# Score corrections contracted over 64 rows instead of a zero-padded 128, in a two-layer attention trunk

### What is the reference?

```python
# layer 0: 128-query blocks see their own and the previous key block
scores = jnp.einsum('bnqkgd,bnskd->bnkgqs', q, kb).astype(jnp.float32) * scale
# layer 1: each 128-query block sees all keys up to its own, c = the two maps
s = jnp.einsum('bqhcd,bshcd->bhcqs', q_blk, k).astype(jnp.float32) * scale
```

### What does the change do?

The low part of k is stored without zeros: one 128 x 512 tile, with m = 0 on rows 0 to 63 and m = 1 on rows 64 to 127. The matmul of the third pass takes only the 64 rows `HALF[m]` of both operands. The memsets of the zeros and their semaphore go. The tiles `vT0` and `alibi1` move to addresses of their own.

```diff
-        kl0_t, e = place("k_lo_padded0", 2 * S, F32R, at=e)
+        kl0_t, e = place("k_lo0", S, F32R, at=e)
...
+        vT0_t, e = place("vT0", S, F32, at=e)
...
-        vT0_t, _ = place("vT0", S, F32, at=e)
...
-        kl1_t, e = place("k_lo_padded1", 2 * S, F32R, at=e)
+        kl1_t, e = place("k_lo1", S, F32R, at=e)
...
+        bias1_t, e = place("alibi1", S, F32, at=e)
...
-        bias1_t, e = place("alibi1", S, F32, at=region + 4 * (KD - 1) * S)
...
-        k_lo = [t[:, :].rearrange("p (m t) -> p m t", m=2) for t in (kl0_t, kl1_t)]
+        k_lo = [t[:, :] for t in (kl0_t, kl1_t)]
...
-            def pad_k_lo(l):
-
-                for m in range(2):
-                    nc.gpsimd.memset(k_lo[l][HALF[1 - m], m, :].bitcast(F32), 0.0).then_inc(k_lo_padded, 1)
-                    pool.wait_ge(k_lo_padded, 2 * l + m + 1)
-
-            pad_k_lo(0)
...
-            pad_k_lo(1)
...
             def k_lo_part(l, j):
                 dve.wait_ge(qk_out, QK0[l] + j + 1)
                 for m in range(2):
-                    ins = nc.vector.tensor_tensor(k_lo[l][HALF[m], m, :], ps[HALF[m], U_BANK + j % 2, :],
+                    ins = nc.vector.tensor_tensor(k_lo[l][HALF[m], :], ps[HALF[m], U_BANK + j % 2, :],
                                                   k_hi[l][HALF[m], m, :].bitcast(F32), ALU.subtract)
...
-                if i == 0 and pair == 0:
-                    pe.wait_ge(k_lo_padded, 2 * (l + 1))
...
                             lo, hi = score_cols(l, blocks, w)
-                            k = k_lo[l][:, m, :] if last else k_hi[l][:, m, :]
+                            rows, k = (HALF[m], k_lo[l]) if last else (slice(0, P), k_hi[l][:, m, :])
                             j = keys_of(l, n)[0] * P
                             mm = nc.tensor.matmul(ps[:, S_BANK + (at - S0[l] + b) % NS, lo:hi],
-                                                  qs[l][:, m, n * P:(n + 1) * P],
-                                                  k[:, j:j + hi - lo], start=not last, stop=last)
+                                                  qs[l][rows, m, n * P:(n + 1) * P],
+                                                  k[rows, j:j + hi - lo], start=not last, stop=last)
```

More of the change, by code:

```diff
@@ L165, in build @@
         on1_t, e = place("o1", S, F32, at=e)
+        bias1_t, e = place("alibi1", S, F32, at=e)
         assert e <= nc.sbuf_usable_end, (e, nc.sbuf_usable_end)
-        bias1_t, e = place("alibi1", S, F32, at=region + 4 * (KD - 1) * S)
-        assert e <= region + 4 * KD * S
         hT = hT_t[:, :].rearrange("p (s k t) -> p s k t", s=2, k=KD)
@@ L300, in build @@
         alibi_made = sem("alibi_made")
-        k_lo_padded = sem("k_lo_padded")
         conv_first = sem("conv_first")
```

### What does the profiler show before the change?

One profiled execution on the slowest core, in us unless ns is written; L12 is line 12 of the kernel. 1 busy time (PEld: TensorE's weight loads), 2 busy tenths in 40 slices (PEclk: granted clock), 3 DMA queues, 4 the chain that ended last, 5 costly groups with the idle time before them and its releaser, 6 DMA issues.

```text
span 1145.9 us, 15863 instructions
## 1 busy us (share of the span) xinstructions
PE 1128.2 (98%) x5700; PEld 956.3 (83%) x5700; DVE 627.6 (55%) x950; ACT 516.4 (45%) x960; POOL 92.7 (8%) x179
## 2 busy tenths in 40 slices
PE   7999999999999999999999999999999999999997
PEld 7999889888888888888788888889888888888886
DVE  5566445756655652225427787756666556652224
ACT  4777534444334431215328777644443344332112
POOL 4011010000000000002103223120000000000001
PEclk8999999999999999999999999999999999999999
DMA  8232043333333324222411312143433333233211
GB/s 223 51 98 65 1 111 91 112 96 105 92 92 97 104 92 147 93 92 57 127 55 56 92 57 73 37 112 92 117 104 92 92 102 99 92 110 111 94 54 74
DMA packets 142013, 104.81 MB, mean 91 GB/s; under 512 B 20780, under 2 KB 129676, under 8 KB 141964
## 3 DMA queue, kind: packets, MB, share of 16 engines
q1 hardware_dynamic: 141964, 104.14, 30.7%
HBM read 102.03 MB, written 2.10 MB: 91 GB/s over the span
## 4 chain that ended last, share of the span: by engine, by line
PE 91%; DVE 4%; ACT 2%; issue 1%; DMA 1%; POOL 1%; DVEq 0%; SPq 0%; POOLq 0%; ACTq 0%
PE ps L1158 82%; PE ps L1267 3%; PE ps L1228 3%; PE ps L1246 2%; PE ps L1164 1%; ACT probs L702 1%; DVE probs L1131 1%; DMA gain_pre<-in_mix_pre_g_dram 1%; DVE x_scaled L890 1%; PE ps L1275 0%; ACT w_ring L643 0%; DVE w_ring L852 0%; ACT squares L651 0%; DVE x_res L876 0%; DVE hT L896 0%
## 5 line engine op out<-in xcount | busy, mean ns | idle before, releaser
L1158 PE MATMUL ps<-hT,w_ring 128*128 128x512 f32 (+1 forms) x3000 | 644.4, 373 | 2.4 <-DVE hT L896 2.4
L1158 PEld LDWEIGHTS ps<-hT,w_ring 128*128 128x128 f32 x3000 | 524.7, 189 | 95.2 <-DVE hT L896 2.8
L1158 PE MATMUL ps<-w_ring,actT 128*128 128x512 f32 x1056 | 240.2, 389 | 0.0
L1158 PEld LDWEIGHTS ps<-w_ring,actT 128*128 128x128 f32 x1056 | 198.1, 188 | 41.0
L1040 DVE SCALAR_TENSOR_TENSOR conv<-ps,small,conv 128x511 f32<-128x511 f32 (+1 forms) x176 | 131.8, 749 | 175.5 <-ACT conv L761 163.6
L852 DVE TENSOR_TENSOR w_ring<-raw_ring,w_ring 128x1024 fp32r<-128x1024 f32 x86 | 104.5, 1223 | 168.5 <-ACT w_ring L643 168.4
L761 ACT ACTIVATE conv<-ps,small 128x512 f32<-128x512 f32 x88 | 68.5, 779 | 267.6 <-PE ps L1158 267.6
L643 ACT ACTIVATE w_ring<-raw_ring 128x1024 fp32r<-128x1024 f32 x86 | 89.8, 1054 | 175.8 <-PE ps L1158 172.3
L1063 DVE TENSOR_TENSOR w_ring<-raw_ring,w_ring 128x1024 fp32r<-128x1024 f32 x88 | 107.2, 1218 | 0.5 <-ACT w_ring L780 0.5
L780 ACT ACTIVATE w_ring<-raw_ring 128x1024 fp32r<-128x1024 f32 x88 | 92.2, 1047 | 0.0
L541 POOL TENSOR_SCALAR small<-small 128x1 f32<-128x1 f32 x32 | 12.3, 383 | 822.2 <-ACT squares L651 822.1
(11 more groups left out here) (92 smaller groups left out, 816.2 us busy)
## 6 DMA issues: line engine op xcount, KB each, us to landing
raw_ring<-in_ffn_w_up_dram SPq DMA_DIRECT2D x88, 512.0 KB, 3.8
raw_ring<-in_ffn_w_down_dram SPq DMA_DIRECT2D x44, 512.0 KB, 3.2
raw_ring<-in_diff_w_qkv_dram SPq DMA_DIRECT2D x24, 512.0 KB, 3.8
raw_ring<-in_swa_w_qkv_dram SPq DMA_DIRECT2D x16, 256.0 KB, 4.2
raw_ring<-in_swa_w_o_dram SPq DMA_DIRECT2D x16, 256.0 KB, 3.9
raw_ring<-in_diff_w_o_dram SPq DMA_DIRECT2D x8, 512.0 KB, 3.2
x_res<-in_x_dram SPq DMA_DIRECT2D x4, 512.0 KB, 6.9
out_dram<-x_res SPq DMA_DIRECT2D x8, 256.0 KB, 2.0
```

The costliest lines, as they stand in the source:

```text
L1158: mm = nc.tensor.matmul(dst, stay, move, start=first and n == 0, stop=last and n == 2)
```

### What were the times without the change?

| | |
|---|---|
| median of 3 runs | 1147.13 us (1145.09 to 1147.64) |
| the profiled execution, its own time | 1147.64 us |
| its span | 1145.9 us |
| TensorE busy (PE) | 1128.2 us, 98% |
| weight loads (PEld) | 956.3 us, 83% |
| VectorE / ScalarE / GpSimd busy | 627.6 / 516.4 / 92.7 us |
| share of PE in the chain that ended last | 91%, of it the score matmuls (L1228) 3% |
| mean granted TensorE clock | 0.996 of full speed |

### What did the forecast say?

TensorE, busy 98% of the span, was taken as the bound. Overlapped correction pairs save 0.56 us per layer 1 step and 0.34 per layer 0 step, 7.2 us over eight each, some 5 counted: 1142 us, 1137 to 1149 in eight of ten cases.

### Faster or slower?

The edit cost 1.2% of the run time.

The changed kernel took 1160.32 us (median of four runs, 1159.17 to 1161.78), the kernel before 1146.87 us beside it: 1.012 of it, 95% interval 1.0108 to 1.0132. It is 13.4 us slower.

The account below looks back on a forecast made before the run.

Parts of the forecast that it names:

- TensorE bounds the kernel where the change acts: Whole kernel: TensorE is busy 98% of the span and carries 91% of the chain that ended last, score matmuls included.
- the memsets and addresses are worth nothing: GpSimd: the two memsets that go lie in stretches where GpSimd waits, and are worth nothing.
- The two corrections of a pair run side by side and the shorter stream is hidden: Score matmuls with low k: each pair overlaps in different PSUM banks, saving 7.2 us, of which some 5 are counted.
- its 7.2 us: Score corrections: saving of 0.56 us per layer 1 step and 0.34 us per layer 0 step, eight steps each.
- The floor of 0.153 us: Correction pairs: a pair takes the longer of one stream and two weight loads of 0.076 us each, 0.153 us.
- Going between full and half height is free: Changes of matmul height: the forecast sum gives them no cost, as the 44-row example shows no gap.
- The 0.076 us: 44-row matmuls: eight start 0.61 us ahead of the next full one, 0.076 each, both changes of shape included.
- If the array must empty at each change: Rival at 128 height changes: 0.16 us each, 20 us lost less 7 saved, 1160 us; chance of slower 0.15.
- the rule that was set aside: Height changes: the skill's rule on the array emptying, set against rows showing no gap and tiles working in parallel.

### Why was the prediction wrong?

The main cause: each change between full-height (128 rows) and half-height (64 rows) matmuls costs TensorE about 0.17 us in the mean, and the change of the kernel put 128 of them, 64 round trips, on the path that sets the end. That is 22 us lost, 8.5 us won back where the two corrections of a pair (the half-height matmuls with the low part of k, on rows 0 to 63 and 64 to 127) run side by side, 13.4 us in all. With the half-height matmul alone put into the kernel before, the time was 1160.62 us, that of the whole change (1160.32). With the same matmuls ordered so that 24 of the 64 round trips go, it fell from 1160.32 to 1153.15 us, 0.30 us for each. With 64 round trips more, which also take the overlap of the pairs away, it rose to 1203.1 us; at most 14 us of that rise belong to a fall of the granted clock in layer 0, and in layer 1, where the clock stayed at 1.00, each further round trip cost 0.33 to 0.36 us.

Point by point:

- *TensorE bounds the kernel where the change acts, and the memsets and addresses are worth nothing.* This held: with the padded tile, memsets (four, two for each layer) and addresses as before, the loss stayed.
- *The two corrections of a pair run side by side and the shorter stream is hidden, some 7 us.* This held, and was worth a little more: with both on the same 64 rows, so that they can't overlap, the kernel took 1168.78 us, 8.5 us above 1160.32. (The forecast counted all four pairs of a step of layer 0 at 256 columns; one has 128, which moves its 7.2 us by 0.1.) The floor of 0.153 us, for the two weight loads of a pair one after the other, did not show: with two pairs in a row the second added 0.11 us, the stream of its 256 columns. The Trainium skill says of the overlap (TensorE: Matmul & The Clock Gate, section Part 3: Packing small matmuls — row/col tiling) that matmuls on distinct row groups start some 4 ns apart. The trace agrees: two half-height matmuls of 0.38 us take 0.39 us together.
- *Going between full and half height is free, since eight 44-row transposes between full matmuls take 0.076 us each, both changes of shape included, and show no gap.* This is the step that failed: the sum put the changes at nothing, and they cost about 22 us. The 0.076 us was misread. It is the time from the start of the first transpose to the start of the next full matmul, over eight, so it holds the wait behind the last transpose alone, spread over all; the wait ahead of the first and the late load of the full matmul lie outside it. The trace of the kernel before, start by start, shows all three (last full matmul, first and last transpose, next full matmul; start us, us, what):

```profile
27.07 0.28 PE L1158 MATMUL ps<-hT,w_ring 128*128 128x256 f32 x1
27.29 0.25 PE L1386 MATMUL ps<-small,conv_rows 44*128 44x44 f32 x1
...
27.74 0.23 PE L1386 MATMUL ps<-small,conv_rows 44*128 44x44 f32 x1
27.90 0.39 PE L1158 MATMUL ps<-hT,w_ring 128*128 128x256 f32 x1
```

The eight transposes start (27.74 - 27.29)/7 = 0.064 us apart. The next full matmul starts 0.16 us behind the last of them, 0.10 more. From the last full matmul to the first transpose pass 0.22 us, where 256 columns take 0.12: 0.10 more. And the first full matmul behind them lasts 0.39 us, not 0.28: its weights come in only then, 0.11 more. That is about 0.3 us for the way there and back, in the trace of the kernel before, and near the price that the runs then showed.

- *If the array must empty at each change, 20 us are lost less 7 saved, 1160 us.* This was given as the way to be slower, at a chance of 0.15, and in the sum it is what happened. Its price, 0.283 us of duration less 0.12 of spacing, is 0.16 us a change; the runs give 0.17: the loss of 13.4 us and the 8.5 us of hidden streams over 128. But the price is not one wait, and that it came out so near is partly luck. In the 256-column groups some 0.09 us pass before the half-height pair starts, and 0.2 us more than the stream needs behind it. Half of that is the load of the pair's own weights, which starts only with the pair: with both matmuls of a pair on the same rows the second started some 0.10 us late, and the full-height matmul behind it some 0.08. The first full-height load behind a pair waits in the same way, and makes the second full-height matmul about 0.1 us later.

The Trainium skill states the rule that was set aside (TensorEngine Tiling (Array Packing), section Key Properties): a change of tiling mode, not of the tile alone, drains TensorE. The trace agrees as far as it can show it: a wait of some 0.09 us stands at each change looked at, and with the late load a change costs 0.17 us in the mean. Within one mode there is nothing of it: the second of two half-height pairs in a row added the 0.11 us of its stream.

That the time grew outside the changed lines is part of the same reading: in the chain that ended last, the 15 projection matmuls behind the 512-column scores went from 3.40 to 3.61 us with the same work, and the 512-column score piece itself fell from 0.92 to 0.88. By starts in the timeline of PE, from the group's first matmul to the next projection matmul, it went from 0.92 (657.78 to 658.70) to 0.98 us (667.27 to 668.25). Whoever goes by that piece of the chain alone would see a gain where there is a loss.

What stays open: the split of a change into a wait and a late load is read from the starts of single matmuls; no run took one of them away alone. That the wait is the emptying of the array is argued and not shown, as no trace here looks into the array. For the kernel as a whole, what the fall of the clock cost in the run with the most changes is known only as an upper bound.

### What carries over to other kernels?

A half-height matmul between full-height ones pays the change twice, here 0.17 us each, while a 128-row matmul half of whose rows are zeros costs what its columns cost: 0.12 us for 256, like the full ones beside it. Packing two halves side by side can pay only when many half-height matmuls stand in a row. Two in a row cost 13.4 us here, and the order with four in a row wherever a group had them was still some 6 us slower than the padding. As an estimate from these numbers, a pair of 256 columns hides 0.12 us and a round trip costs 0.30 to 0.36, so about three such pairs in a row would break even; no run shows it. Where a trace holds a small example of what a change will do often, read the starts on either side of it one by one; a mean over the example spreads out the cost of leaving it, and leaves out that of entering it. And look for the cost of a matmul in the start of the next one, in whatever line that stands.

### What did the runs show of the hardware?

Two half-height matmuls on rows 0 to 63 and 64 to 127, into two PSUM banks, overlapped almost fully even in fp32r with 512 columns (two take 0.50 us together, where one alone lasts up to 0.501). In the run with a change of height behind nearly every score matmul, the granted clock fell in the attention of layer 0 (means of 0.94 and 0.90 in two stretches of 55 us, 1.00 in the changed kernel), after TensorE had started matmuls 0.31 us apart in place of 0.12, though PE reads as busy for all of both stretches. In the same run it stayed at 1.00 in layer 1. The three other runs and the changed kernel kept it in both layers.
